# A norm between two weight-streaming matmul stages: operand made pair by pair inside the stage before, root applied to the results of the stage behind

## The diff under test

The operand of out2 is written to `hid`, where the FFN activations lie later, so `X` is free during out2. In out2, as soon as a pair of tiles of `x_res` has its sum, ScalarE writes the rounded product of the pair with the norm's gain to `X` and squares the pair, VectorE writes the low half, and TensorE adds the pair's squares to the column sums between two chunks. The last pair follows behind out2. The root is taken in the first turn of up2a, and is no longer in the operand: it is multiplied onto each group's results (128x512) on VectorE, in up2a and up2b, before the convolution reads them. The diff also adds helpers that nothing calls and drops semaphores that nothing used; these are left out here.

```diff
+        sq_up = place("sq_up", [P, DT, S], at=REG + 64 * KB)
...
 # ScalarE
+            def row_rstd():
+                act.wait_ge(ss_ready, nrm[0] + 1)
+                link(nc.scalar.activation(lnv[:, :], pss[:, 0, 0:S], ACT.Ln, scale=1.0 / D, bias=eps_col[:, 0:1]))
+                nc.scalar.activation(rstd[:, :], lnv[:, :], ACT.Exp, scale=-0.5).then_inc(rs_ready, 1)
+                nrm[0] += 1
+            def pair_square(sqb, src, t):
+                nc.scalar.activation(sqb[:, ds(t, 2), :], src[:, ds(t, 2), :], ACT.Square).then_inc(pair_sq, 1)
...
             def conv_after(j, k0):
                 def after(i, g):
-                    act.wait_ge(ps_free, sums_done(j, i, g))
+                    act.wait_ge(rows_unit, 2 * (k0 + i) + g + 1)
...
-                act.wait_ge(pe_chunk, J["in2p"].h0 + 2 * J["in2p"].n)
-                nc.scalar.activation(X[:, 0:8, 0:S], proj2[:, V2:V2 + 8, :], ACT.Copy).then_inc(S2["hi"], 1)
+                nc.scalar.activation(hid[:, 0:8, 0:S], proj2[:, V2:V2 + 8, :], ACT.Copy).then_inc(S2["hi"], 1)
...
-                nc.scalar.activation(X[:, 8:16, 0:S], pful[:, :, :], ACT.Copy).then_inc(S2["phi"], 1)
+                nc.scalar.activation(hid[:, 16:24, 0:S], pful[:, :, :], ACT.Copy).then_inc(S2["phi"], 1)
             if runs("out2"):
-                job(J["out2"])
+                def pair_high(t):
+                    for a in range(2):
+                        o = PAR["ffn_norm_g_2"][0] + a
+                        ins = nc.scalar.activation(X[:, ds(t + a, 1), 0:S].rearrange("p a s -> p (a s)"),
+                                                   x_res[:, ds(t + a, 1), :].rearrange("p a s -> p (a s)"),
+                                                   ACT.Identity, scale=par[:, ds(t + o, 1)])
+                    ins.then_inc(pair_hi, 1)
+                    pair_square(sq_up, x_res, t)
+
+                def side(i, p, final):
+                    if p == 1 and not is_first(i):
+                        act.wait_ge(add_done, 8 + 2 * i)
+                        apart()
+                        pair_high(4 * i - 2)
+                    if p == 5:
+                        act.wait_ge(add_done, 9 + 2 * i)
+                        apart()
+                        pair_high(4 * i)
+                job(J["out2"], None, side, None, True)
                 act.wait_ge(add_done, 16)
-                norm_stats(x_res, sq)
-                norm_operand(sq)
+                pair_high(14)
             if runs("up2a"):
-                job(J["up2a"], conv_after(J["up2a"], 0), None, ACT.Silu)
+                def side(i, p, final):
+                    if p == 3 and is_first(i):
+                        row_rstd()
+                        act.preload_act_table(ACT.Silu)
+                job(J["up2a"], conv_after(J["up2a"], 0), side, ACT.Silu, True)
...
 # VectorE
             if runs("out2"):
-                job(J["out2"], lambda i, g: t_g[:, :, :], add_y(J["out2"], x_res))
+                def pair_low(n, t):
+                    dve.wait_ge(pair_hi, n)
+                    for a in range(2):
+                        o = PAR["ffn_norm_g_2"][0] + a
+                        xt = X[:, ds(t + a, 1), :].rearrange("p a s -> p (a s)")
+                        ins = nc.vector.scalar_tensor_tensor(xt[:, S:2 * S], x_res[:, ds(t + a, 1), :].rearrange("p a s -> p (a s)"),
+                                                             par[:, ds(t + o, 1)], xt[:, 0:S].bitcast(F32), ALU.mult, ALU.subtract)
+                    ins.then_inc(pair_out, 1)
+
+                def side(i, p, final):
+                    if p == 3 and not is_first(i):
+                        pair_low(2 * i, 4 * i - 2)
+                    if p == 7:
+                        pair_low(2 * i + 1, 4 * i)
+                job(J["out2"], lambda i, g: t_g[:, :, :], add_y(J["out2"], x_res), side, True)
+                pair_low(8, 14)
                 rsn[0] += 1
-                norm_operand(x_res, sq, P_("ffn_norm_g_2"), None)
 
             def conv(j, k0, f0, g0):
                 def after(i, g):
                     t0 = (24 if j.name == "up2b" else 0) + (HIDT if g else 0)
                     n = 4 * (k0 + i) + 2 * g
+                    dve.wait_ge(rs_ready, rsn[0])
+                    dve.wait_ge(ps_free, sums_done(j, i, g))
+                    nc.vector.tensor_tensor(cu[:, g, :, 2:], cu[:, g, :, 2:], mid(rstd[:, :], 2), ALU.mult).then_inc(rows_unit, 1)
...
 # TensorE
+            def pair_sum(sqb, n, t):
+                pe.wait_ge(pair_sq, n)
+                k = n - 1 if is_static(n) else 1
+                for a in range(2):
+                    ins = mm(pss[:, 0, 0:S], ones[:, :], sqb[:, ds(t + a, 1), :].rearrange("p a s -> p (a s)"),
+                             k % 8 == 0 and a == 0, k % 8 == 7 and a == 1)
+                if k % 8 == 7:
+                    ins.then_inc(ss_ready, 1)
+                    nrm[0] += 1
...
-                job(J["out2"], lambda g: X, ready)
-                norm_sum(sq)
+                def side(i, p):
+                    if p == 2 and not is_first(i):
+                        pair_sum(sq_up, 2 * i + PAIRS["out2"], 4 * i - 2)
+                    if p == 6:
+                        pair_sum(sq_up, 2 * i + PAIRS["out2"] + 1, 4 * i)
+                job(J["out2"], lambda g: hid, ready, side, lambda kk: kk if kk < 8 else kk + 8)
             if runs("up2a"):
-                job(J["up2a"], lambda g: X, x_ready())
+                def ready(g, c):
+                    if g == 0:
+                        pe.wait_ge(pair_out, 2 * c + 2)
+
+                def side(i, p):
+                    if p == 2 and is_first(i):
+                        pair_sum(sq_up, PAIRS["out2"] + 8, 14)
+                job(J["up2a"], lambda g: X, ready, side)
```

More of the change, by code:

```diff
@@ L290, in two_block_kernel @@
         y_ready = sem("y_ready")
+        pair_hi, pair_out, rows_unit = sem("pair_hi"), sem("pair_out"), sem("rows_unit")
+        pair_sq = sem("pair_sq")
         out_done = sem("out_done")
@@ L293, in two_block_kernel @@
                                           "s", "mx", "e", "es", "pn", "pt", "pto", "pv", "hi", "lo", "kv_now", "step")}
-        SH = {n: sem("hg_" + n) for n in ("act", "prep", "ln", "cp", "d", "exp", "pr", "vt", "vo", "sa", "sb", "ma", "mb",
-                                          "sc", "sco", "o", "oo", "sq", "ss", "rs", "full", "hi", "lo", "lbm", "lbe", "s", "vx", "m", "mo", "lr", "g1", "g2", "k", "cum", "pq", "rk", "nm")}
+        SH = {n: sem("hg_" + n) for n in ("act", "prep", "ln", "cp", "d", "exp", "pr", "ma", "o", "oo", "sq", "ss", "rs", "full", "hi", "lo", "lbm", "lbe", "s", "vx", "m", "mo", "lr", "g1", "g2", "k", "cum", "pq", "rk", "nm")}
         S2 = {n: sem("a2_" + n) for n in ("sq", "ss", "rs", "qk", "vt", "vo", "row", "rowo", "dr", "hk", "s", "mx", "e",
@@ L299, in two_block_kernel @@
         local, hl, mul_done, add_done, cmid = [sem(n) for n in ("dve_local", "hg_local", "mul_done", "add_done", "cmid")]
-        SC = {n: sem("cv_" + n) for n in ("zero", "aff", "acc")}
+        SC = {n: sem("cv_" + n) for n in ("aff", "acc")}
         def col(i, c0, step):
@@ L409, in sums_done @@
             return group_no(j, i, g) + 2
+        PAIRS = {"out2": 0}
         LATE = {"m1": "hg", "up1b": "dn1a"}
@@ L682, in early_squares, with pair_squares @@
                 return after
+            def row_rstd():
[5 more added lines that the diff above has]
+                nc.scalar.activation(sqb[:, ds(t, 2), :], src[:, ds(t, 2), :], ACT.Square).then_inc(pair_sq, 1)
+            def pair_squares(j, sqb, summed):
+                def side(i, p, final):
+                    if p == 1 and not is_first(i):
+                        summed(i - 1, 3)
+                        pair_square(sqb, y, 8 * i - 2)
+                    if p - 2 in j.ends and p != 1:
+                        g = j.ends[p - 2]
+                        summed(i, g)
+                        pair_square(sqb, y, 8 * i + 2 * g)
+                return side
             opn = [0]
@@ L1420, in residual, with pair_scaled, pairs_scaled, side @@
                 dve.wait_ge(y_ready, 4 * k)
+            def pair_scaled(n, t, coefs):
+                dve.wait_ge(pair_sq, n)
+                for a in range(t, t + 2):
+                    ins = nc.vector.tensor_scalar(y[:, a, :], y[:, a, :], coefs[:, a:a + 1], None, ALU.mult)
+                ins.then_inc(local, 1)
+                ln[0] += 1
+            def pairs_scaled(j, n0, coefs):
+                def side(i, p, final):
+                    if p == 3 and i == 1:
+                        pair_scaled(n0 + 4, 6, coefs)
+                    if p - 4 in j.ends and p - 4 < j.n - 4:
+                        g = j.ends[p - 4]
+                        pair_scaled(n0 + 4 * i + g + 1, 8 * i + 2 * g, coefs)
+                return side
+            def add_scaled(q):
+                t = slice(4 * q, 4 * q + 4)
```

(53 more changed lines are left out.)

## The program it belongs to

```python
a = moba_attention(q, k, heads(v), rel_bias)
m = multiscale_pool(p, pool_w[l], pool_scale[l])
x = x + jnp.concatenate([a, m], axis=-1) @ w_out[l]                                  # out2
x = x + conv_ffn(rms_norm(x, ffn_norm_g[l]), w_up[l], conv_w[l], conv_b[l], w_down[l])

def rms_norm(x, g):
    y = x * lax.rsqrt(jnp.mean(x * x, axis=-1, keepdims=True) + EPS)
    return y * g

def conv_ffn(h, w_up, conv_w, conv_b, w_down):
    u = h @ w_up                                  # up2a, up2b
    u_pad = jnp.pad(u, ((0, 0), (CONV_WIDTH - 1, 0), (0, 0)))
    y = conv_b
    for i in range(CONV_WIDTH):
        y = y + conv_w[i] * u_pad[:, i:i + S]
    gate, val = jnp.split(y, 2, axis=-1)
    return (jax.nn.silu(gate) * val) @ w_down     # dn2a, dn2b
```

## Baseline

| | us |
|---|---|
| median of 3 runs | 2819.06 (2818.96 to 2823.63) |
| the profiled execution | 2819.45, span 2817.4 |
| PE busy | 2626.9 (93% of the span) |
| DVE busy | 1792.3 (64%) |
| ACT busy | 1311.0 (47%) |
| mean granted TensorE clock | 0.964 of full speed |

### Its profile

One profiled execution on the slowest core, in us unless ns is written; L12 is line 12 of the kernel. 1 busy time (PEld: TensorE's weight loads), 2 busy tenths in 40 slices (PEclk: granted clock), 3 DMA queues, 4 the chain that ended last, 5 costly groups with the idle time before them and its releaser, 6 DMA issues.

```text
span 2817.4 us, 42063 instructions
## 1 busy us (share of the span) xinstructions
PE 2626.9 (93%) x15018; PEld 2271.8 (81%) x15018; DVE 1792.3 (64%) x2166; ACT 1311.0 (47%) x1654; POOL 22.4 (1%) x32
## 2 busy tenths in 40 slices
PE   5889889999997999999999988998989999999998
PEld 4777778887786888888888867887778888888886
DVE  6878887777676555577555545445567665466664
ACT  1435454555543444444444444544445554455542
POOL 0000000000000000000000000010000000000000
PEclk8789999999998999999999999999999999999999
DMA  9888784444484556698666534643535566556564
GB/s 374 316 274 269 257 279 146 147 144 137 154 286 133 179 179 188 208 309 279 182 188 187 189 120 143 189 147 99 177 120 179 187 191 194 187 179 191 182 193 136
DMA packets 491939, 550.65 MB, mean 195 GB/s; under 512 B 18776, under 2 KB 448864, under 8 KB 491840
## 3 DMA queue, kind: packets, MB, share of 16 engines
q1 hardware_dynamic: 489840, 542.10, 59.7%
q0 software_dynamic: 2000, 7.22, 0.9%
HBM read 547.14 MB, written 2.11 MB: 195 GB/s over the span
## 4 chain that ended last, share of the span: by engine, by line
PE 75%; DVE 12%; ACT 5%; issue 5%; DMA 1%; SPq 1%; DVEq 0%; ACTq 0%; POOL 0%
PE psg L1561 69%; PE pss L1561 4%; DVE w_lo L1063 2%; ACT w_hi L648 2%; DVE gate_acc_mix L1044 1%; DMA raw<-in_w_in 1%; DVE first_acc L1141 1%; DVE sq L1100 1%; DVE X L1105 1%; SPq L512 1%; DVE sq L1097 0%; DMA stage<-in_w_ada 0%; DVE x_res L1417 0%; DVE proj L1027 0%; ACT X L690 0%
## 5 line engine op out<-in xcount | busy, mean ns | idle before, releaser
L1561 PE MATMUL psg<-X,w_hi 128*128 128x512 f32 x4768 | 1705.8, 403 | 45.3 <-issue 20.5
L1063 DVE TENSOR_TENSOR w_lo<-raw,w_hi 128x1024 fp32r<-128x1024 f32 x832 | 1006.8, 1225 | 754.9 <-ACT w_hi L648 746.3
L1561 PE MATMUL psg<-X,w_lo 128*128 128x256 f32 x4768 | 1324.3, 283 | 0.0
L648 ACT ACTIVATE w_hi<-raw 128x1024 fp32r<-128x1024 f32 x832 | 866.6, 1056 | 882.3 <-PE psg L1561 853.5
L1561 PEld LDWEIGHTS psg<-X,w_hi 128*128 128x128 f32 x4768 | 900.0, 191 | 260.0 <-issue 29.7
L1561 PEld LDWEIGHTS psg<-X,w_lo 128*128 128x128 f32 x4768 | 912.8, 191 | 14.7 <-issue 1.4
L1561 PE MATMUL psg<-hid,w_hi 128*128 128x512 f32 x1408 | 492.3, 394 | 0.0
L1561 PE MATMUL psg<-hid,w_lo 128*128 128x256 f32 x1408 | 387.9, 279 | 0.0
L1561 PEld LDWEIGHTS psg<-hid,w_hi 128*128 128x128 f32 x1408 | 262.0, 187 | 60.1
L1561 PEld LDWEIGHTS psg<-hid,w_lo 128*128 128x128 f32 x1408 | 264.0, 188 | 2.9
L633 ACT ACTIVATE half<-psg 128x512 f32<-128x512 f32 x205 | 119.0, 580 | 10.1 <-PE psg L1561 10.1
(11 more groups left out here) (284 smaller groups left out, 1574.1 us busy)
## 6 DMA issues: line engine op xcount, KB each, us to landing
raw<-in_w_in SPq DMA_DIRECT2D x212, 512.0 KB, 4.6
raw<-in_w_ffn_in SPq DMA_DIRECT2D x176, 512.0 KB, 3.7
raw<-in_w_up SPq DMA_DIRECT2D x176, 512.0 KB, 4.6
raw<-in_w_ffn_out SPq DMA_DIRECT2D x88, 512.0 KB, 4.5
raw<-in_w_down SPq DMA_DIRECT2D x88, 512.0 KB, 4.4
gate_w_mix<-in_w_ada SPq DMA_DIRECT2D x160, 256.0 KB, 5.0
stage<-in_w_ada SPq DMA_DIRECT2D x64, 512.0 KB, 10.1
raw<-in_w_out SPq DMA_DIRECT2D x64, 512.0 KB, 3.5
```

The source lines that it names most:

```text
L648: nc.scalar.activation(w_hi[:, half_slot(j, p), :, :], raw[:, slot_of(j, p), :, :], ACT.Copy).then_inc(hi_ready, 1)
L1063: nc.vector.tensor_tensor(w_lo[:, hs, :, :], raw[:, slot_of(j, p), :, :], w_hi[:, hs, :, :].bitcast(F32), ALU.subtract).then_inc(raw_used, 1)
L1561: return nc.tensor.matmul(out_, l, r_, start=start, stop=stop)
```

## Measured

The edit hardly moved the run time (-0.45%).

The kernel took 2807.57 us (median of 5 runs, 2804.50 to 2809.27) against 2819.06 us before (5 runs beside them, 2818.17 to 2823.63): ratio 0.9955, 95% interval 0.9943 to 0.9966. That is faster, by 11.5 us, a small gain but clear of the noise. Run again later with 5 runs it took 2803.02 us beside 2820.70 us: ratio 0.9934 (0.9921 to 0.9948), 17.7 us. The forecast was 2803 us, between 2798 and 2810. The profiled execution took 2804.97 us, span 2803.1.

A forecast was written before the change was run, and what follows sets the result against it. Bound at the seam between out2 and up2a by a serial tail costing 27.1 us; column sums leave 19.4, less 3 for the root's stall and 0.4 for waits gives 16 us: 2803 us, between 2798 and 2810; faster 0.91.

The forecast's parts named there:

- The tail of 35.5 us with 8.4 us of real work in it: Seam from out2's last matmuls to up2a's fourth chunk: 35.5 us, three chunks are 8.4 us of work, 27.1 us is removable.
- The sums of the squares stay on TensorE at 7.7 us, plus 0.4 us of waits on the squares: Between out2's chunks: column sums cost about 7.7 us at full clock, leaving 19.4 us; 0.4 us allowed for short waits.
- The root stalls up2a's first turn by 3 us, once: First group of up2a: root (about 4.7 us) and multiply make some 14.2 us, a single stall of 3 us.
- the sum of 16 us: Whole kernel: predicted net gain, 19.4 - 3 - 0.4 = 16 us.
- The multiply costs nothing in the steady turns: Steady groups: VectorE's multiply adds about 0.7 us, making 10.4 us against 11.3 allowed by four chunks; no TensorE cost.
- an overrun in each of 44 groups: Strongest way to end slower: each group's longer chain overruns 11.3 us by 0.5, 22 us in all, 2825 us; slower 0.04.

## Review

### Why the prediction was right, and where it missed

**The main cause.** The kernel is faster because TensorE no longer waits between out2 and up2a. From out2's third chunk (the first that needs the second half of out2's operand; a chunk is 16 matmuls) to up2a's fourth, it took 120.3 us and now takes 100.15 us, in two traces of the changed kernel; the kernels do the same matmuls there. Of these 20.2 us, 4.1 are given back at once in up2a, which leaves 16.0 us from out2's third chunk to the end. Measured over that stretch, the root on the results with all pairs made behind out2 gives 8.0 us (median 2810.4 us against 2820.4); squares and sums inside out2 with the root still in the operand give 2.2 us (2817.6 against 2820.4); both halves give 16.0; the new place of out2's operand alone gives 0.1. So the halves need each other: as long as the operand carries the root, four quarters of 4.7 us each must follow it, and as long as the pairs come late, ScalarE's 1.5 us a pair and the sums stand between the chunks.

**The tail of 35.5 us with 8.4 us of real work in it.** The forecast took this tail, from out2's matmuls to up2a's fourth chunk, to shrink to three chunks of up2a, since six of the eight pairs are ready when out2 ends and the last is needed three chunks later. Right. The low halves of the seventh and eighth pair were done at 2043.6 and 2046.9 us, and the fourth chunk, which needs the eighth, began at 2049.75, right behind the third and the last sum.

**The sums of the squares stay on TensorE at 7.7 us, plus 0.4 us of waits on the squares.** A little too dear: eight sums of 0.86 to 0.97 us are 7.2 us, and TensorE waited for none of them, as ScalarE had each pair's square ready in time. With 0.35 us by which the chunks of out2 themselves ran shorter, the seam gave 20.2 us where 19.0 were forecast.

**The root stalls up2a's first turn by 3 us, once.** The mechanism was right: three table loads of 1.28 us and two activations of 0.47 and 0.42 us stand ahead of the first eviction, from the end of the first group to the next split it took 13.7 us where 14.2 were forecast, and TensorE waited 2.7 us ahead of the ninth chunk. The term was too small, because it had nothing for the clock behind the wait: there the granted clock was 0.73 and 0.84 of full speed for 8 us. With the root's computation left out there is neither wait nor lower clock, and up2a from its fourth chunk and dn2a took 400.0 us instead of 404.4, so root, wait and clock cost 4.4 us. These two misses, 1.2 us too little at the seam and 1.1 to 1.4 us too little for the root, cancel, and that is luck: the sum of 16 us was met by the traces, its terms were not.

The Trainium skill, "ScalarE: Activation LUTs", section "What ACT_TABLE_LOAD costs", gives 1283 ns for a load and about 2.66 us for a switch with its drain. This case's load takes 1.28 us, and the logarithm starts 0.02 us behind it, so no drain shows here. An estimate by the page's 2.66 us gives 8 us for three switches; the three loads measured 3.8 us, and the measurement decides.

**The multiply costs nothing in the steady turns.** Right. The forecast was that from a group's end to the next split of weights it takes 10.4 us with the multiply, against 11.3 us for four chunks; it took 10.5. Every group of up2a from the fifth on is taken 11.30 us behind the one before it (one of them 11.36 to 11.37), with the multiply, without it and before the change. The multiply on 4 of 512 columns shortened the one wait from 2.7 to 2.2 us, and in that execution the clock stayed at full speed behind it, which made 2.2 us in all. The forecast's way to a slower kernel, an overrun in each of 44 groups, didn't happen once.

**The time.** The first five runs had a median of 2807.6 us (11.5 us gained), five later ones 2803.0 us (17.7 us gained), both inside the forecast's range. The stretch from out2's third chunk on took 853.5 us in both traces. What differs between them lies ahead, where the change adds no work: that chunk came between 1947.5 and 1950.8 us in eight traces of seven kernels, at 1947.9 in the kernel before and at 1949.6 and 1947.6 in two executions of the changed one. In one place the clock can be read. At 420 us the first trace of the changed kernel was 1.6 us ahead of the kernel before, and at 430 us it was 1.5 us behind. In between, the windows view has for the kernel before

```profile
421.70:425.60 3.90, 3.89 (x33) 3.59 (x34) 3.83 (x5) 0.91 (x1) 0.00 (x0) 0.66 0.87 299
425.60:428.60 3.00, 3.00 (x18) 2.58 (x18) 1.88 (x3) 0.08 (x1) 0.00 (x0) 1.00 0.80 243
```

and for the changed kernel

```profile
425.60:427.00 1.40, 1.40 (x6) 1.21 (x5) 0.34 (x1) 0.00 (x0) 0.00 (x0) 0.50 0.80 208
427.00:430.00 3.00, 3.00 (x12) 2.52 (x12) 0.00 (x0) 0.03 (x1) 0.00 (x0) 0.59 0.30 107
```

Matmuls of the same job, behind the same wait of 3.2 us, ran 18 in 3 us at clock 1.00 in one and 12 in 3 us at 0.59 in the other. The Trainium skill, "TensorE: Matmul & The Clock Gate", section "What's actually happening", says that the number of matmuls at the low clock is "run-variable" for one and the same kernel. These lines, of two kernels with the same work up to there, fit it.

But this doesn't explain why the first median was the higher one. The second traced execution of the changed kernel had the lower clock in the same place: over 420 to 440 us the granted clock was 0.67 in both, against 0.78 in the kernel before. The 2.0 us between the two executions were there already when that wait ended (420.14 and 418.07 us). With only the operand of out2 moved it was 0.67 as well, and with the root multiplied onto 4 of 512 columns, where that operand is moved too, it was 0.79. So the lower clock there is tied to no part of the change. What makes the stretch ahead of out2 vary, and the first median high, stays open; only one execution of those five was traced, the one of 2804.97 us.

### What to carry to other kernels

A norm between two matmul stages has two kinds of work in it, what needs only the new rows and what needs their root. Put the second kind behind the next matmul, as a factor on its results, and the first kind can move into the stage ahead; here 2.2 and 8.0 us for the halves became 16.0 us together. The root then still needs a place in ScalarE's order: ask by how much it delays the preparation of later weights, and add to the wait what the lower clock may take behind it, here 1.6 us behind one of 2.7 us.

### What the runs showed that was not expected

A wait of 2.7 us in an otherwise unbroken run of matmuls was followed by 8 us at 0.73 and 0.84 of the full clock, and one of 2.2 us in another kernel by none, which is why leaving out 0.7 us of VectorE's work per group moved the whole stretch by 2.2 us. With all pairs made behind out2 the wait was 2.5 us and the clock behind it 0.60 and 0.97. The kernels with the waits of 2.2 and 2.5 us were traced once each, so whether the length of the wait decides isn't shown. Second, programs with the same work ahead of the change reach it up to 3.4 us apart, as much as some of the effects asked about; the stretches read inside one trace repeated to 0.1 us (853.5 and 853.5), the medians of five runs only to 4.6 us.
